# A gMLP layer on eight cores: x loaded tile by tile from two queues, two weight panels in halves, scales first, the bias of v in four parts

**Profiler page.** The page is one execution under the profiler, slowest core; times in us unless marked ns, Lnnn a source line. Parts: engine busy times, 40 slices in busy tenths (PEclk is TensorE's granted clock), DMA queues, the critical chain, the costliest instruction groups (busy, mean ns, idle before and its releaser), DMA issues.

```text
span 381.2 us, 6365 instructions; the slowest of 8 cores (378.3 to 381.2 us)
## 1 busy us (share of the span) xinstructions
PE 369.2 (97%) x2524; PEld 342.5 (90%) x2524; DVE 266.5 (70%) x398; ACT 214.3 (56%) x343; POOL 44.7 (12%) x56
## 2 busy tenths in 40 slices
PE   6889999999999999999999999999999999999994
PEld 5668888899999999999999999999999998888882
DVE  2794658556867697556599999998888888445421
ACT  3946394766644535445467667766665665334312
POOL 0332002001221240101242100000000000000001
PEclk9899999999999999999999999999999999999999
DMA  6979625343646433654454355775554554455302
GB/s 169 326 238 234 211 77 166 110 136 141 206 159 198 159 111 121 213 184 175 168 192 166 132 200 176 217 208 177 187 199 167 181 197 175 169 202 179 115 0 110
DMA packets 18606, 65.29 MB, mean 171 GB/s; under 512 B 2064, under 2 KB 2448, under 8 KB 18448
## 3 DMA queue, kind: packets, MB, share of 16 engines
q1 hardware_dynamic: 18432, 64.77, 50.8%
q10 hardware_dynamic: 144, 0.12, 0.1%
HBM read 63.82 MB, written 1.05 MB: 170 GB/s over the span
## 4 chain that ended last, share of the span: by engine, by line
PE 91%; DVE 3%; DMA 3%; issue 1%; SPq 1%; ACT 0%; POOLq 0%; POOL 0%
PE ps L715 87%; DMA w_raw<-weights 3%; PE ps L764 2%; DVE operand_a L519 2%; DVE w_lo L431 1%; PE ps L765 1%; PE ps L864 0%; SPq L253 0%; PE ps L739 0%; ACT w_hi L290 0%; PE ps L745 0%; DVE scratch L653 0%; POOLq L66 0%; POOL r_out L660 0%; DVE mixed L477 0%
## 5 line engine op out<-in xcount | busy, mean ns | idle before, releaser
L431 DVE TENSOR_TENSOR w_lo<-w_raw,w_hi 128x1024 fp32r<-128x1024 f32 x113 | 141.7, 1258 | 69.2 <-ACT w_hi L290 68.8
L290 ACT ACTIVATE w_hi<-w_raw 128x1024 fp32r<-128x1024 f32 x113 | 119.0, 1056 | 109.5 <-PE ps L715 100.2
L715 PE MATMUL ps<-operand_a,w_hi 128*128 128x258 f32 x768 | 138.5, 282 | 0.0
L715 PEld LDWEIGHTS ps<-operand_a,w_hi 128*128 128x128 f32 x768 | 119.1, 189 | 0.0
L715 PE MATMUL ps<-operand_a,w_lo 128*128 128x258 f32 x384 | 108.8, 283 | 0.0
L715 PE MATMUL ps<-operand_b,w_hi 128*128 128x258 f32 x448 | 82.2, 285 | 0.0
L715 PEld LDWEIGHTS ps<-operand_a,w_lo 128*128 128x128 f32 x384 | 72.5, 189 | 0.0
L715 PEld LDWEIGHTS ps<-operand_b,w_hi 128*128 128x128 f32 x448 | 69.3, 189 | 0.1
L715 PE MATMUL ps<-w_hi,operand_a 128*128 128x512 f32 x192 | 63.0, 404 | 4.8 <-DVE w_lo L525 3.2
L715 PE MATMUL ps<-operand_b,w_lo 128*128 128x258 f32 x224 | 63.2, 282 | 0.0
L715 PE MATMUL ps<-w_hi,operand_c 128*128 128x512 f32 x176 | 55.7, 395 | 0.0
(11 more groups left out here) (82 smaller groups left out, 298.3 us busy)
## 6 DMA issues: line engine op xcount, KB each, us to landing
w_raw<-weights SPq DMA_DIRECT2D x113, 512.0 KB, 3.4
x<-x_t SPq DMA_DIRECT2D x3, 384.0 KB, 10.0
row<-v_bias SPq DMA_DIRECT2D x1, 1024.0 KB, 11.8
out<-scratch SPq DMA_DIRECT2D x4, 256.0 KB, 2.3
b_s<-gate_bias SPq DMA_DIRECT2D x1, 520.0 KB, 10.3
w_raw<-weights SPq DMA_DIRECT2D x2, 256.0 KB, 5.4
row<-out_gain SPq DMA_DIRECT2D x1, 512.0 KB, 6.9
x<-x_t SPq DMA_DIRECT2D x2, 192.0 KB, 4.4
```

The costliest lines, as they stand in the source:

```text
L290: nc.scalar.activation(w_hi[:, p % SPLIT, :], w_raw[:, p % RAW, :], ACT.Copy).then_inc(w_hi_ready, 1)
L431: nc.vector.tensor_tensor(w_lo[:, p % SPLIT, :], w_raw[:, p % RAW, :], w_hi[:, p % SPLIT, :].bitcast(f32), ALU.subtract).then_inc(w_ready, 1)
L715: mm = nc.tensor.matmul(out_ap, left[l], right[r], start=first and n == 0, stop=last and n == 2)
```

**Timings so far.**

| quantity | value |
|---|---|
| time, median of 3 runs (lowest to highest) | 382.39 us (382.27 to 382.67) |
| the profiled execution: its own time | 382.96 us |
| its span on the slowest core (spans of the 8 cores) | 381.2 us (378.3 to 381.2) |
| TensorE matmul busy | 369.2 us, 97% |
| VectorE / ScalarE / GpSimd busy | 70% / 56% / 12% |
| chain that ended last, by engine | PE 91%, DVE 3%, DMA 3%, issue 1% |
| granted TensorE clock, slices 1, 2, 3 of 40 (tenths) | 9, 8, 9 |
| one weight panel: size, median us from issue to landing | 512 KB, 3.4 |

**Task.**

```python
# x (1, 2048, 1024) float32, one layer: gMLP mixer, then a convolutional FFN
x = x + mixer_gmlp(rms_norm(x, a_norm_g), a_w_in, a_b_in, a_v_norm_g, a_w_s, a_b_s, a_w_out)
x = x + conv_ffn(rms_norm(x, ffn_norm_g), ffn_w_up, ffn_conv_w, ffn_conv_b, ffn_w_down)
return rms_norm(x, final_norm_g)

def mixer_gmlp(h, w_in, b_in, v_norm_g, w_s, b_s, w_out):
    z = gelu(h @ w_in + b_in)              # 1024 -> 4096
    u, v = split(z, 2)
    v = rms_norm(v, v_norm_g)              # then 4 groups of 512 features, chunks of 128 tokens
    v = einsum('gts,bcsgd->bctgd', tril(w_s), v) + b_s
    return (u * v) @ w_out                 # 2048 -> 1024
def conv_ffn(h, w_up, conv_w, conv_b, w_down):
    g, v = split(causal_dwconv(h @ w_up, conv_w) + conv_b, 2)    # 1024 -> 2 * 2816, 3 taps
    return (silu(g) * v) @ w_down
```

**Patch.** x is loaded as eight single tiles. Tiles 0 to 3 are issued by ScalarE, before its table load, with the first 16 columns of `params` (the gains of both norms) behind tile 0; the other columns are loaded later by SyncE. SyncE starts with panels 0 and 1, each as two halves of 512 columns, and ScalarE and VectorE also split these by halves; then it issues tiles 4 to 7 ahead of panels 2 and 3. The bias of v, one load of 1024 KB behind panel 4 before, becomes four loads of 256 KB behind panels 3, 7, 10 and 13, and each group waits for its own.

```diff
+    HALVED = 2
+    X_BY_ACT = 4
+    B_V_AT = (3, 7, 10, 13)
...
-            def load_x(n):
-                k0, k1 = X_PIECES[n]
-                sp.dma_start(x[:, k0:k1, :], x_t[:, k0:k1, :]).then_inc(x_loaded[n], 16)
-
-
-            load_x(0)
-            sp.dma_start(w_raw[:, 0, 0:COLS], weights[0, :, 0:COLS]).then_inc(first_loaded, 16)
-            load_x(1)
-            sp.dma_start(w_raw[:, 0, COLS:PANEL], weights[0, :, COLS:PANEL]).then_inc(w_loaded[0], 16)
-            for p in range(1, PANELS):
+            def load_x(k):
+                sp.dma_start(x[:, k, :], x_t[:, k, :]).then_inc(x_loaded[k], 16)
+
+
+            for p in range(PANELS):
                 if p >= RAW:
                     sp.wait_ge(w_ready, p - RAW + 1)
-                if p + 1 < len(X_PIECES):
-                    load_x(p + 1)
+                if X_BY_ACT <= 2 * p < KT:
+                    load_x(2 * p)
+                if p < HALVED:
+                    sp.dma_start(w_raw[:, p, 0:COLS], weights[p, :, 0:COLS]).then_inc(first_loaded[p], 16)
+                    sp.dma_start(w_raw[:, p, COLS:PANEL], weights[p, :, COLS:PANEL]).then_inc(w_loaded[p], 16)
+                    continue
+                if X_BY_ACT <= 2 * p < KT:
+                    load_x(2 * p + 1)
                 sp.dma_start(w_raw[:, p % RAW, :], weights[p]).then_inc(w_loaded[p % RAW], 16)
 
+                if p in B_V_AT:
+                    f = B_V_AT.index(p)
+                    cols = slice(f * COLS, (f + 1) * COLS)
+                    sp.dma_start(b_v[:, cols], v_bias[cols].partition_broadcast(P)).then_inc(b_v_loaded[f], 16)
                 if p == RAW:
-                    sp.dma_start(b_v[:, :], v_bias.partition_broadcast(P)).then_inc(b_v_loaded, 16)
+                    sp.dma_start(par[:, 2 * KT:], params[:, 2 * KT:]).then_inc(par_loaded, 16)
...
-            act.dma_start(par[:, :], params).then_inc(par_loaded, 16)
+            act.dma_start(x[:, 0, :], x_t[:, 0, :]).then_inc(x_loaded[0], 16)
+            act.dma_start(par[:, 0:2 * KT], params[:, 0:2 * KT]).then_inc(gains_loaded, 16)
+            for k in range(1, X_BY_ACT):
+                act.dma_start(x[:, k, :], x_t[:, k, :]).then_inc(x_loaded[k], 16)
 
             act.wait_ge(constants, 2)
             nc.scalar.activation(squares[:, 0:1], minus_half[:, 0:1], ACT.Gelu_apprx_tanh).then_inc(table_loaded, 1)
             act.wait_ge(table_loaded, 1)
 
-            act.wait_ge(par_loaded, 16)
-            for n, (k0, k1) in enumerate(X_PIECES):
-                act.wait_ge(x_loaded[n], 16)
-                for k in range(k0, k1):
-                    nc.scalar.activation(xg[:, 0, k, :], x[:, k, :], ACT.Copy,
-                                         scale=g_mix[:, k:k + 1]).then_inc(xg_hi_ready, 1)
-                if n == 0:
-                    act.wait_ge(first_loaded, 16)
-                    nc.scalar.activation(w_hi[:, 0, 0:COLS], w_raw[:, 0, 0:COLS], ACT.Copy).then_inc(first_hi_ready, 1)
-                    continue
-                if n == 1:
-                    act.wait_ge(w_loaded[0], 16)
-                    nc.scalar.activation(w_hi[:, 0, COLS:PANEL], w_raw[:, 0, COLS:PANEL],
+            act.wait_ge(gains_loaded, 16)
+            for k in range(KT):
+                q = k // 2
+                act.wait_ge(x_loaded[k], 16)
+                nc.scalar.activation(xg[:, 0, k, :], x[:, k, :], ACT.Copy, scale=g_mix[:, k:k + 1]).then_inc(xg_hi_ready, 1)
+                if q < HALVED and k % 2 == 0:
+                    act.wait_ge(first_loaded[q], 16)
+                    nc.scalar.activation(w_hi[:, q, 0:COLS], w_raw[:, q, 0:COLS], ACT.Copy).then_inc(first_hi_ready, 1)
+                elif q < HALVED:
+                    act.wait_ge(w_loaded[q], 16)
+                    nc.scalar.activation(w_hi[:, q, COLS:PANEL], w_raw[:, q, COLS:PANEL],
                                          ACT.Copy).then_inc(w_hi_ready, 1)
-                else:
-                    split(n - 1)
-                q = n - 1
-                nc.scalar.activation(x_sq[:, 2 * q:2 * q + 2, :], x[:, 2 * q:2 * q + 2, :],
-                                     ACT.Square).then_inc(x_squared, 1)
+                elif k % 2:
+                    split(q)
+                if k % 2:
+                    nc.scalar.activation(x_sq[:, 2 * q:2 * q + 2, :], x[:, 2 * q:2 * q + 2, :],
+                                         ACT.Square).then_inc(x_squared, 1)
...
+                    if i == 0:
+                        act.wait_ge(par_loaded, 16)
...
-            dve.wait_ge(par_loaded, 16)
-            for n, (k0, k1) in enumerate(X_PIECES):
-                for k in range(k0, k1):
-                    dve.wait_ge(xg_hi_ready, k + 1)
-                    nc.vector.scalar_tensor_tensor(out=xg[:, 1, k, :], in0=x[:, k, :], scalar=g_mix[:, k:k + 1],
-                                                   in1=xg[:, 0, k, :].bitcast(f32), op0=ALU.mult,
-                                                   op1=ALU.subtract).then_inc(xg_ready, 1)
-                if n < 2:
-                    dve.wait_ge(*((first_hi_ready, 1), (w_hi_ready, 1))[n])
-                    cols = slice(n * COLS, (n + 1) * COLS)
-                    nc.vector.tensor_tensor(w_lo[:, 0, cols], w_raw[:, 0, cols], w_hi[:, 0, cols].bitcast(f32),
-                                            ALU.subtract).then_inc((first_ready, w_ready)[n], 1)
-                else:
-                    split(n - 1)
+            dve.wait_ge(gains_loaded, 16)
+            for k in range(KT):
+                q = k // 2
+                dve.wait_ge(xg_hi_ready, k + 1)
+                nc.vector.scalar_tensor_tensor(out=xg[:, 1, k, :], in0=x[:, k, :], scalar=g_mix[:, k:k + 1],
+                                               in1=xg[:, 0, k, :].bitcast(f32), op0=ALU.mult,
+                                               op1=ALU.subtract).then_inc(xg_ready, 1)
+                if q < HALVED:
+                    hi, ready = ((first_hi_ready, first_ready), (w_hi_ready, w_ready))[k % 2]
+                    dve.wait_ge(hi, q + 1)
+                    cols = slice(k % 2 * COLS, (k % 2 + 1) * COLS)
+                    nc.vector.tensor_tensor(w_lo[:, q, cols], w_raw[:, q, cols], w_hi[:, q, cols].bitcast(f32),
+                                            ALU.subtract).then_inc(ready, 1)
+                elif k % 2:
+                    split(q)
...
-                    dve.wait_ge(b_v_loaded, 16)
...
+                    dve.wait_ge(b_v_loaded[f], 16)
...
-                        if p == 0 and t == 0:
-                            pe.wait_ge(first_ready, 1)
+                        if p < HALVED and t == 0:
+                            pe.wait_ge(first_ready, p + 1)
```

More of the change, by code:

```diff
@@ L166, in z_bank @@
             return Z_BANKS[j % len(Z_BANKS)]
+        gains_loaded = sem("gains_loaded")
         par_loaded = sem("par_loaded")
-        X_PIECES = ((0, 1), (1, 2)) + tuple((k, k + 2) for k in range(2, KT, 2))
-        x_loaded = [sem(f"x_loaded{k}") for k in range(len(X_PIECES))]
+        x_loaded = [sem(f"x_loaded{k}") for k in range(KT)]
         ws_loaded = sem("ws_loaded")
-        b_v_loaded = sem("b_v_loaded")
+        b_v_loaded = [sem(f"b_v_loaded{f}") for f in range(GROUPS)]
         b_s_loaded = sem("b_s_loaded")
@@ L179, in program @@
         first_ready = sem("first_ready")
-        first_loaded = sem("first_loaded")
+        first_loaded = [sem(f"first_loaded{p}") for p in range(HALVED)]
         table_loaded = sem("table_loaded")
@@ L612, in _ @@
                     dve.wait_ge(b_s_loaded, 16)
+                    dve.wait_ge(par_loaded, 16)
                 if p == O0 - 1:
```

**Forecast.** The prediction took landing and splitting the first four panels and eight x tiles, through VectorE's run, as the bound: 1.9 us from panel 1, 2.5 with less interleaving, so 382.4 - 2.5 = 379.9 us, 377.8 to 381.9 in 8 of 10 cases.

**Effect.** Change in run time: +0.16%.

| | kernel before | changed kernel |
|---|---|---|
| time, median of 21 runs each | 382.54 us | 383.18 us |
| ratio (95% interval) | 1 | 1.0016 (1.0009 to 1.0023) |
| profiled execution: spans of the 8 cores | 378.3 to 381.2 us | 380.0 to 381.2 us |
| ScalarE's first operation on x, mean of 8 cores | 4.61 us | 7.28 us |
| VectorE begins tiles 4 and 5, mean of 8 cores | 14.05 us | 14.78 us |

The change was to bring 2.5 us and costs 0.6 us. The last three rows come from one profiled execution of each kernel, read on every core.

What follows compares the result with a forecast made beforehand.

Steps and rivals of the forecast that it cites:

- the start of VectorE's run on tiles 4 and 5: VectorE's run from tiles 4 and 5, at 15.04 us before, is the path; its start comes 2.5 us sooner.
- The run behind it: VectorE's run through tile pair, panel, tile pair and last panel's split, to 25.0 us, was expected to keep its length.
- the price of issuing from ScalarE: Four more issues of about 0.4 us ahead of ScalarE's table load move its first operation from 4.15 to about 4.6 us.
- this delay would be absorbed: ScalarE's later first operation lies ahead of the start of VectorE's run and is absorbed by that run's loads.
- panel 1 would land and be split 1.9 us sooner: Panel 1's second half is issued about 0.9 us earlier; the tail behind its landing shrinks from 2.3 to about 1.3 us.
- The half microsecond added for less interleaving: At the start, less interleaving with loads needed later may add half a microsecond of gain, making 2.5 us.
- The gap ahead of panel 0's second half: The 2.31 us gap ahead of panel 0's second half should mostly vanish, but only turn into waiting ahead of panel 2.
- The other side: Smaller x packets from a second queue slow the weights, panel 1 lands no sooner: 383.4 us; slower by over 0.2%, 0.10.
- The lowered clock: Later table load with a lowered clock behind a longer wait costs about a microsecond, part of the 383.4 us case.

**Why the prediction was wrong.**

The prediction took the start of VectorE's run on tiles 4 and 5 as the point that sets the end, and moved it 2.5 us forward. In the means of eight cores that start went back instead, from 14.05 to 14.78 us, the norm's sums behind panel 3 (where TensorE has done its first four panels) from 28.15 to 28.82, and the time rose by 0.64 us. The run behind it kept its length, as forecast: 9.74 us against 9.99 on core 4. The main cause is that four tiles of x went into ScalarE's queue, around the gains and beside SyncE's loads: what is needed first landed later there, and everything behind it started later.

**The step that failed: the price of issuing from ScalarE.** The prediction counted only four more issues of 0.4 us ahead of the table load, let ScalarE's first operation move from 4.15 to 4.6 us, and had that absorbed. ScalarE's first operation on x moved to 7.28 us in the mean of eight cores, from 4.61. The issues themselves were sized about right, as ScalarE's table was ready at 4.8 us in the mean; but the operation then waited 2.44 us more for its loads, on six of the eight cores by the profile for the gains. For when its loads would land, the sum had no term. What delays it is SyncE's queue. It sends out panels 0 and 1 and the later loads at the same time, and in the first 8 us 1.35 MB move in the mean of the cores, against 1.33 before, so the total is unchanged and the needed loads share it with later ones. Three runs show this. With all tiles of x issued by SyncE again and the rest of the change kept, the kernel took 382.23 us, 0.9989 of before (0.9977 to 1.0001), against 1.0016 (1.0009 to 1.0023) with ScalarE issuing four of them. With the issuing of tiles 0 to 3 by ScalarE alone put into the kernel before, it took 386.40 us, by its ratio 0.9% more. With SyncE held back until the gains had landed, the gains took 3.5 us to land, not 6.3, and the first operation started at 4.7 to 5.6 us although the table was still loaded late.

The Trainium skill's page DMA: Bandwidth & Descriptors, section Issuing engines are not separate DMA queues, says that DMAs started by different engines run on the same 16 DMA engines and interleave; its section Queues, rings and completion order says that each of those engines takes turns between the queues, packet by packet. The runs agree as to the sharing: the gains, second in their queue, landed in 6.3 us beside a second busy queue and in 3.5 us without it. By what turns, no run here shows.

**The step that this delay would be absorbed.** The prediction had the later first operation absorbed by the loads ahead of VectorE's run, and counted TensorE's own start for nothing. But TensorE's first panel hangs on that operation too. Its first matmul moved from 6.84 to 9.28 us in the mean of the cores. Up to the norm's sums it then waited only 0.69 us in all, against 2.84 before: it starts 2.44 us later, waits 2.15 us less and is 0.38 us longer busy, which makes the 0.67 us by which it is late. So in the changed kernel TensorE's late start is nearly a path of its own, and on cores 2 and 6 it is the path: however early VectorE's run had come, about 0.7 us was left to gain in the mean (an estimate: the 0.69 us of waits).

**The step that panel 1 would land and be split 1.9 us sooner.** It was worked out from the issue of panel 1's second half (at 2.2 us instead of 3.11) and from its shorter split. The landing did come sooner: in the mean of the cores it was at 10.62 us, before at 11.70 for the whole panel, and on core 4 even 1.9 us sooner. But ScalarE began to split that half only at 12.89 us, 2.3 us after it had landed, because the gains and the tiles of x that have to come ahead were late: the chain now goes through a tile of x on six of the eight cores, and through the gains on the other two. The half microsecond added for less interleaving had the wrong sign. Even without ScalarE's issuing, VectorE's run started only 0.4 us sooner than before, 13.61 us against 14.05; there eight loads share one queue, each taking about 0.47 us to issue, and panel 1's second half, issued at about 4.1 us, landed at 11.64, no sooner than before. So the rest of the change was worth some 0.4 us (the ratio 0.9989 of 382.5 us), with an interval from 0.9 us to nothing, not 2.5.

**The gap ahead of panel 0's second half.** The forecast that it would vanish held, but by luck, for a reason that the prediction didn't have: TensorE starts later (on core 4 at 9.56 us, not 6.16), so what comes second has landed by then. In the run with all tiles of x issued by SyncE, where the first matmul is at 6.5 us in the mean, the gap is there on four cores, 0.65 to 2.09 us. This is also why a first operation 2.7 us later costs only 0.7 us at VectorE: the waits behind it were swallowed by the one ahead of it.

**The other side was seen, with another mechanism.** The prediction named slower weights and a longer wait with a lowered clock as the strongest way to the other side, at 383.4 us, and gave slower by over 0.2% a chance of 0.10. Measured were 383.18 us, 0.16% more, which is in its class of within 0.2% (0.14). That the number lies near 383.4 is luck: the rival looked for the cause in packet sizes on the weights' path, and panel 1's weights landed sooner; what was late were the tiles and gains. The lowered clock came, but did not cost the microsecond: behind the wait of 3.0 to 4.4 us ahead of TensorE's first panel the first matmuls took 0.63 us instead of 0.40, on every core (granted clock 0.50 on core 2 from 8 to 14 us), and yet TensorE's busy time up to the norm's sums grew only from 18.47 to 18.85 us in the mean, as five cores had such matmuls before too. The range, 377.8 to 381.9 us, left no room for a start that only changes its order.

Not settled: by how much ScalarE's queue is outweighed. Its 0.79 MB went in 720 packets, a mean of 1.1 KB, and SyncE's 2.96 MB in 1474, a mean of 2.0 KB (core 4, first 16 us). Whether the smaller packets get the smaller share was not tried. The split of the bias and the halves were not tried one by one either.

**What to carry to other kernels.**

While loads set the pace, a second issuing queue brought no more bytes here (1.35 MB in the first 8 us against 1.33, mean of the cores); it took away the order in which they land. Keep what is needed first in one queue, in order of need, or check on the trace that the first load's landing time has not grown; holding the other queue back restored the order here, but the time, 382.68 us, was then no better than before. Before a delay is called absorbed, follow it down every engine that hangs on it: here TensorE's waits, 2.84 us in the mean, took up most of it and were then used up. And when a start is read from one core, read it on all: the time is that of the slowest core, and a gain in the mean core can be lost there to one longer wait and the half clock behind it.

**What the runs showed of the hardware.**

A load of 8 KB took 6.3 us to land behind a tile of 192 KB, beside a second queue with later loads, and 3.5 us when that queue was held; ahead of the tile in its own queue it took 3.2 us beside the same second queue, and 112.5 KB, alone in the queue, 3.3 us (all on core 4). A load's size says little about its landing here; its place in the order does.

One queue kept the order better than two, though as many bytes moved (3.72 MB in 16 us in both, mean of the cores): with all tiles of x on SyncE's queue the first operation was at 3.7 to 5.0 us on the eight cores, with four of them on ScalarE's at 6.5 to 7.9.

A wait of 2.86 us on TensorE was followed by a stretch of 4 us at a granted clock of 0.50, 1.2 GHz; two panels then took 11.45 us, not 8.9. On another core of the same run a wait of 2.09 us was followed by matmuls at full clock (granted 1.00).
